# Weights of a transformer block loaded in 2 MB pairs of ring slots instead of 1 MB single slots

**Profiler page.** One profiled execution on the slowest core, in us unless ns is written; L12 is line 12 of the kernel. 1 busy time (PEld: TensorE's weight loads), 2 busy tenths in 40 slices (PEclk: granted clock), 3 DMA queues, 4 the chain that ended last, 5 costly groups with the idle time before them and its releaser, 6 DMA issues.

```text
span 757.3 us, 5144 instructions; the slowest of 8 cores (752.3 to 757.3 us)
## 1 busy us (share of the span) xinstructions
PE 421.7 (56%) x2060; PEld 135.7 (18%) x2060; DVE 268.9 (36%) x418; ACT 77.8 (10%) x194; POOL 156.3 (21%) x135
## 2 busy tenths in 40 slices
PE   4799998887666666794604660036610076300664
PEld 0122332332111221452301110001100011000111
DVE  0500696221000000267578007781057600377002
ACT  0000012541000010020212000120001100010100
POOL 0000000000000000033587232323222233275100
PEclk9899999999999999898656996559975599855898
DMA  8999999999999999999999999999999999999992
GB/s 249 340 346 345 339 335 337 343 341 340 334 344 346 348 338 332 340 345 344 331 338 340 343 341 329 338 338 340 346 340 328 338 346 341 341 334 341 333 344 78
DMA packets 35213, 250.54 MB, mean 331 GB/s; under 512 B 4050, under 2 KB 4306, under 8 KB 4854
## 3 DMA queue, kind: packets, MB, share of 16 engines
q0 software_dynamic: 18432, 134.23, 51.8%
q1 hardware_dynamic: 16758, 115.99, 45.0%
HBM read 249.68 MB, written 0.52 MB: 330 GB/s over the span
## 4 chain that ended last, share of the span: by engine, by line
DMA 77%; PE 8%; DVE 7%; POOL 4%; issue 1%; SPq 1%; ACT 0%; DVEq 0%; POOLq 0%
DMA ring<-weights 35%; DMA ring<-exp_v,expert 26%; DMA ring<-exp_u,expert 16%; POOL ring L315 4%; PE z L344 2%; DVE prod L879 2%; DVE uc L880 2%; PE sc L614 2%; PE z L394 1%; DVE ring L1049 1%; PE z L397 1%; PE yps L364 1%; PE misc L364 0%; PE sc L367 0%; PE tr L421 0%
## 5 line engine op out<-in xcount | busy, mean ns | idle before, releaser
L614 PE MATMUL sc<-ring,spread 128*64 128x512 f32 x512 | 132.4, 646 | 239.6 <-DMA ring<-exp_v,expert 211.0
L1049 DVE SCALAR_TENSOR_TENSOR ring<-ring,x 128x2048 f32<-128x2048 f32 x64 | 146.8, 2294 | 185.3 <-DMA ring<-exp_u,expert 185.3
L315 POOL DMA_INDIRECT ring<-exp_u,expert x64 | 68.0, 1062 | 332.7 <-DVE expert L1034 211.8
L315 POOL DMA_INDIRECT ring<-exp_v,expert x64 | 86.8, 1356 | 101.2 <-DVE ring L1049 74.4
L344 PE MATMUL z<-ring,xT 128*64 128x512 f32 x384 | 90.6, 602 | 21.6 <-DMA ring<-weights 21.6
L614 PEld LDWEIGHTS sc<-ring,spread 128*64 128x64 f32 x512 | 33.5, 145 | 338.7 <-DMA ring<-exp_v,expert 295.8
L344 PE MATMUL z<-ring,x1T 128*64 128x256 f32 x256 | 36.0, 443 | 13.4 <-DMA ring<-weights 12.0
L344 PE MATMUL z<-ring,mT 128*64 128x512 f32 x128 | 31.0, 604 | 17.8 <-DMA ring<-weights 17.1
L344 PEld LDWEIGHTS z<-ring,xT 128*64 128x64 f32 x384 | 24.4, 136 | 73.8 <-DMA ring<-weights 37.2
L748 ACT ACTIVATE hid_g<-hid 128x8 f32<-128x8 f32 x8 | 1.7, 208 | 299.1 <-DVE ring L1049 299.1
L364 PE MATMUL yps<-ring,xT 128*64 128x512 f32 x64 | 19.1, 676 | 14.6 <-DMA ring<-weights 14.6
(11 more groups left out here) (209 smaller groups left out, 286.3 us busy)
## 6 DMA issues: line engine op xcount, KB each, us to landing
ring<-weights SPq DMA_DIRECT2D x108, 1024.0 KB, 33.7
xT<-x_t SPq DMA_DIRECT2D x1, 1152.0 KB, 10.7
ring<-exp_u,expert POOLq DMA_INDIRECT x64, 40.9
ring<-exp_v,expert POOLq DMA_INDIRECT x64, 40.3
out<-y SPq DMA_DIRECT2D x2, 256.0 KB, 2.1
xT<-x_t SPq DMA_DIRECT2D x1, 384.0 KB, 3.9
par<-params SPq DMA_DIRECT2D x1, 272.0 KB, 13.8
row_sel<-row_sel SPq DMA_DIRECT2D x1, 108.0 KB
```

What stands on the lines that cost most here:

```text
L315: pool.indirect_dma_start(ring[n % RING][:, :], None, table, bass.IndirectOffsetOnAxis(ap=expert[:, unit, k:k + 1], axis=0)).then_inc(gath ...
L614: m = pe.matmul(sc[T * e:T * e + T, b, :], spread[:, unit, k, :], w[:, c:c + B], start=False, stop=last)
L1049: dve.scalar_tensor_tensor(out=row, in0=row, scalar=1.0, in1=x2[:].rearrange("p c f -> p (c f)"), op0=ALU.mult, op1=ALU.mult, accum_out=hi ...
```

**Old kernel.**

| | before |
|---|---|
| median of 3 executions | 757.97 us (757.78 to 758.9) |
| profiled execution: span of its slowest core | 757.3 us |
| spans of the 8 cores in it | 752.3 to 757.3 us |
| TensorE busy | 421.7 us (56%) |
| VectorE busy | 268.9 us (36%) |
| GpSimd busy | 156.3 us (21%) |
| DMA packets, bytes, mean rate | 35,213, 250.54 MB, 331 GB/s |
| chain of waits that ended last: share of DMA | 77% |

**Task.**

```python
z = x @ w_in + b_in
glu_in, q, k, v, gate_a, gate_b = jnp.split(z, SPLITS, axis=-1)
...
y_conv = u @ w_conv_out                              # u: GLU, causal depthwise conv, LayerNorm, swish
m = jax.nn.sigmoid(gate_a) * y_conv + jax.nn.sigmoid(gate_b) * y_attn
x = _layer_norm(ALPHA * x + m @ w_mix_out, ln1_g[l], ln1_b[l])
# experts: 8 heads, top 16 of 128 x 128 keys each
q = (xc @ w_peer_q).reshape(C, PEER_HEADS, 2, HALF_KEY)
...
u = expert_u[eidx]                                   # 128 rows of 2048 for each token
h = jnp.einsum('cd,ced->ce', xc, u)
a = jax.nn.gelu(h, approximate=False) * g
y = jnp.einsum('ce,ced->cd', a, expert_v[eidx])
```

**Modification.** Two slots that lie next to each other in SBUF are now one buffer of 16 KB per partition, and one transfer of 2 MB fills both. The weights are laid out in HBM so that the 16 KB of one partition are contiguous. So there are 54 weight transfers instead of 108. A load waits until both of its slots are released, and the two share one `landed` semaphore. The gathers still fill single slots, and the compute reads single slots as before.

```diff
+PAIR = 2
...
-        ring = [fixed(f"ring{i}", [P, SLOT]) for i in range(RING)]
+        pairs = [fixed(f"ring{i}", [P, PAIR * SLOT]) for i in range(RING // PAIR)]
+        ring = [pairs[i // PAIR][:, SLOT * (i % PAIR):SLOT * (i % PAIR) + SLOT] for i in range(RING)]
...
-        landed = [sem(f"landed{i}") for i in range(RING)]
+        landed = [sem(f"landed{i}") for i in range(RING // PAIR)]
...
             if n < N_W:
-                return landed[n % RING], 16 * (n // RING) + 16
+                return landed[n % RING // PAIR], 16 * (n // RING) + 16
...
             def load(n):
                 if n >= RING:
-                    sp.wait_ge(*freed(n))
-                sp.dma_start(ring[n % RING][:, :], weights[n]).then_inc(landed[n % RING], 16)
+                    sp.wait_ge(*freed(n + PAIR - 1))
+                sp.dma_start(pairs[n % RING // PAIR][:, :], weights[n // PAIR]).then_inc(landed[n % RING // PAIR], 16)
...
             load(0)
             sp.dma_start(xT[:, 4:KD, :], x_t[:, 4:KD, :]).then_inc(x_landed[1], 16)
-            load(1)
+            load(PAIR)
...
-            for n in range(2, N_W):
+            for n in range(2 * PAIR, N_W, PAIR):
                 load(n)
...
+    weights = weights.reshape(N_W // PAIR, PAIR, P, SLOT).transpose(0, 2, 1, 3).reshape(N_W // PAIR, P, PAIR * SLOT)
```

**After the run.** Change in run time: -0.21%.

| | before | after |
|---|---|---|
| median of 10 executions each, on the same chip | 757.71 us (757.12 to 758.9) | 756.16 us (754.98 to 757.23) |
| profiled execution: spans of the 8 cores | 752.3 to 757.3 us | 748.9 to 755.0 us |
| weights stretch, 25 to 333 us, mean of 8 cores | 340.9 GB/s | 343.5 GB/s |
| gathers, 410 to 700 us, mean of 8 cores | 339.1 GB/s | 338.8 GB/s |

The ratio is 0.9979 with a 95% interval of 0.9970 to 0.9988: a gain of 1.55 us, small but clear of noise.

A forecast was written before the change was run, and what follows sets the result against it. The prediction took the 16 DMA engines to bound the core. A packet gain of 0 to 1 us and a start cost of 0 to 0.5 us summed to -1 to +0.5 us: 757.6 us, range 753.5 to 761.5.

The forecast's parts named there:

- DMA bounds the core there, and no engine runs dry: Weight stage and gathers: 16 DMA engines always busy at 338 to 343 GB/s, TensorE waits; queue still holds some 26 us.
- later release and later landing: Weight loads: issue about one slot (3.1 us) later; compute sees a pair's first 3.1 us later, time TensorE already waits.
- the gain from packets is 0 to 1 us: Weight stream: halving 13,824 packets of 8 KB to 6,912 of 16 KB saves only 0 to 1 us of fixed cost.
- the two queues' equal rates: Software queue 342 GB/s, hardware queue 340 GB/s, small packets included: taken as evidence against any sizeable fixed cost per packet.
- a cap on bytes: Both large DMA queues: a shared limit on bytes sets their rate, whatever the kind of issue or access pattern.
- The prediction's way to a slower end: Hardware queue: 16 KB packets make 16 engines' concurrent addresses collide; its 341 us grows 1%, giving 761.4 us; slower 0.23.
- its mirror case: Hardware queue: the same 1% the other way, a faster weight stream, would give 754.6 us; faster 0.27.
- The sum itself: Whole kernel: packet gain 0 to 1 us against start delay 0 to 0.5 us, together -1 to +0.5 us, near 757.6.

**Why the prediction held in its range, and which step of it missed.**

**The main cause.** The kernel got 1.55 us faster (757.71 to 756.16 us, ratio 0.9979, 0.9970 to 0.9988) because its weights move in DMA packets of 16 KB instead of 8 KB. In the weight stretch, 25 to 333 us, the DMA engines are busy all the time before and after, but move 343.5 instead of 340.9 GB/s. With the changed kernel's transfers, layout, waits and semaphores kept, and only the two slots of a pair moved apart in SBUF so that a row lands as two packets of 8 KB, the rate was 338.4 GB/s, where the kernel before has 339.9 on that chip, and the gain turned into a loss (ratio 1.0015, 1.0004 to 1.0027).

**Right: DMA bounds the core there, and no engine runs dry.** The prediction argued from busy DMA engines at 338 to 343 GB/s. The DMA share stayed at 1.00 from 25 to 333 us, before and after, so a faster stream could shorten the kernel, and most of what it gained was there at the end.

**Right: later release and later landing cost nothing that shows.** A load of a pair waits for two slots. The prediction took the least time from issue to landing, 29.1 us between 101 and 150 us, less 3.1 us for one slot, as what the queue would still hold: 26 us. On that same core, core 6, it was 21.4 us after; on core 3 it went from 26.1 to 23.1 us; the mean over the 8 cores went from 28.5 to 23.4 us. So the queue lost about 2 us more than forecast and stayed far from empty. TensorE's first matmul came about 3.2 us later (mean of the cores, 9.0 to 12.3 us), as forecast. It cost nothing that shows, because the DMA engines set the pace: up to 25 us the cores moved 274 GB/s before and 276 after.

**Wrong: "the gain from packets is 0 to 1 us".** The step took the two queues' equal rates, 342 and 340 GB/s, as the sign of a cap on bytes behind which a cost per packet would hide. But both queues moved packets of 8 KB, so their equality said nothing of what a packet costs. The runs show it. On one chip, a packet's time on its engine (its bytes times 16, divided by the rate) was 197.2 ns for 4 KB at 332.4 GB/s, 386.1 ns for 8 KB at 339.5 GB/s (the kernel before with the new layout alone, ratio 0.9997) and 764.5 ns for 16 KB at 342.9 GB/s. Doubling the first gives 394.3 ns, 8.3 over the second; doubling the second gives 772.2 ns, 7.6 over the third. So by these rates a packet that is saved gives back some 8 ns; the rates of the first two profiles, 340.9 and 343.5 GB/s, give 5.8 ns. The 6,912 saved are 432 on each engine, and 432 times 5.8 to 7.6 ns is 2.5 to 3.3 us: the term that stood in the sum as 0 to 1 us. A steadier measure is the mean span of the 8 cores over all executions on one chip. With transfers of 2 MB it was 757.3 us with 8 KB packets and 753.9 us with 16 KB packets (12 executions each), 3.4 us or 8.0 ns a packet. The dose bears it out the other way: with transfers of 1 MB in 4 KB packets, 864 packets more on each engine, the rate asks for 864 times 8.3 ns, 7.2 us, and the kernel took 767.52 us, a ratio of 1.0097 or 7.4 us. (The rates and this time come from one run, so this shows only that the loss lies in the weight stretch.)

The Trainium skill, "DMA: Bandwidth & Descriptors", section "Why small descriptors are slow (HBM only)", names a fixed overhead of about three cycles for each packet and tells it for 256-byte descriptors. The traces agree that there is a fixed cost, here still visible at 8 KB. The Trainium skill, "DMA: Bandwidth & Descriptors", section "Measured (HBM→SBUF, 128 partitions, SWDGE, issued from GpSimd)", reads about 10.5 ns a packet from a transfer of 4 KB in 64 packets. The 5.8 to 8.3 ns above are of that order, though they are what a packet adds beside its bytes, on the hardware queue.

**Why less than 3.3 us came out.** The kernel's time fell by 1.55 us at first and, with the changed kernel run again beside the kernel before, by 1.7 us (ratio 0.9976). The 3.3 us rest on rates, and a rate comes from one profiled execution. In the repeated run that execution had a mean span of 752.8 us over the 8 cores, but all 12 had 753.9 us. Against the 756.1 us of the kernel before (29 executions) that is 2.2 us, or 5.2 ns a packet. The time of the slowest core fell by 2.0 us in the mean of the executions and by 1.7 us in the median; the interval of the ratio, 0.9965 to 0.9987, holds both.

What is left between 2.2 us and the 3.4 us of packet size at equal transfers is a loss of 1.2 us that larger packets had to outweigh. It shows in both runs that had transfers of 2 MB with 8 KB packets (one with rows 1 MB apart in HBM, one with split slots): both took 1.0015 times the kernel before, 1.1 us more. It can belong to the larger transfers, and then the change paid it too, or to rows that are moved as two pieces, which the changed kernel doesn't have, and then what a saved packet gave here is the 5.2 ns and not the 8.0. The start points in part to the second. Up to 25 us these two runs moved 266 and 269 GB/s; the changed kernel, with transfers as large, moved 276, and every kernel with transfers of 1 MB 274 to 277. Over 25 us this is worth 0.5 to 0.7 us. No run had transfers of 1 MB with packets of 16 KB, so the rest stays open, and so does whether fewer transfers save something that rows in two pieces hide.

**What was excluded.** The number of transfers as the sole cause: with 54 transfers of 2 MB but 8 KB packets nothing was left of the gain, and with 108 transfers, as before, but 4 KB packets the kernel lost 7.4 us. One long contiguous run in HBM as the cause: it was kept with the split slots, and the gain went all the same. The places of the reads in HBM: with the new layout alone, 759.99 against 759.96 us. The prediction's way to a slower end, 16 KB packets whose addresses collide, didn't come: the stretch got 0.8% faster. That is near its mirror case, 1% the other way, for which it had named no mechanism.

**The size of the miss.** The centre of the forecast, 757.6 us, was 1.4 us above the measured 756.16 us. 0.26 us of this is the starting point, as the kernel before has a median of 757.97 us over 3 executions and 757.71 over 10; the rest is the mis-sized term. The sum itself, -1 to +0.5 us from 757.97, ends at 756.97 us and doesn't hold the measured time. The range did, because it had been widened for a whole stream 1% slower or faster. So the prediction was right that little would change, and for the little that did its sum had the term too small.

**What to carry to other kernels.**

DMA engines that were busy without a gap still spent a fixed part of that time on every packet, 5 to 8 ns here. Count the packets, and price them from two sizes of packet, never from two queues whose packets are alike. For a price this small, take all executions and all cores, and not one profile. Make a partition's row contiguous on both sides, in HBM and in SBUF, since either side's gap cuts the packet; a larger transfer without larger packets brought nothing. From 8 KB packets to 16 KB the gain was little, 0.8 to 1.0% of the rate of that stream; cutting them to 4 KB cost 1% of the whole kernel.

**What the hardware showed that was not expected.**

- SyncE's issue of one weight load took 2,596 ns at the median with 1 MB in 8 KB packets, and 328 ns with 2 MB in 16 KB packets; with 2 MB in 8 KB packets it took 3,080 and 2,000 ns (the profiled core of each run; 706 to 3,232 ns over all cores). So the short median of 328 ns, the same on all 8 cores of the changed kernel, came with the larger packets and not with the larger transfer; why isn't shown. It costs nothing that shows here, as the DMA engines stay busy. Over the whole run, first before and then after (ns min/median/max):

```profile
L281 SPq DMA_DIRECT2D ring<-weights x108: 327/2596/8263, 1.2 to 317.4; - x108
```

```profile
L283 SPq DMA_DIRECT2D ring<-weights x54: 327/328/7757, 1.2 to 317.6; - x54
```

- Beside the gathers the weights ended earlier: on the profiled cores the last weight transfer on the chain of waits landed at 366 us before (core 6) and 356 us after (core 3), both issued at 317 to 318 us. Between 333 and 410 us the cores moved 338.8 and 339.0 GB/s, so this moved the order of the work and not the total. First before, then after (start, us, what):

```profile
317.45 48.81 DMA ring<-weights
```

```profile
317.61 38.88 DMA ring<-weights
```
